# A two-part encoder kernel on eight cores: another order, and other places in memory, where attention ends and the gated merge begins

### What is the reference?

```python
h = _rmsnorm(x, norm_gain[l])
z = h @ w_in[l]
a_in, a_gate, q, k, v, b_gp, g_logits = jnp.split(z, splits, axis=-1)
y_a = (_multiscale_pool(a_in, w_pool[l], pool_scale[l]) * jax.nn.silu(a_gate)) @ w_proj_a[l]
# att: three groups of 8 heads of 64, dilation 1, 4, 16, 129 keys each; the groups are
# combined by their softmax denominators: sum over g of (P_g V_g) / sum over g of denominator_g
att = _dilated_attention(q.reshape(shp), k.reshape(shp), v.reshape(shp), rel_bias)
y_b = (att * jax.nn.silu(b_gp)) @ w_proj_b[l]
gates = jax.nn.sigmoid(g_logits.reshape(B, S, 2, D) + b_gate[l])
merged = gates[:, :, 0] * y_a + gates[:, :, 1] * y_b
x = x + merged @ w_out[l]
return _rmsnorm(x, final_gain)        # D_MODEL = 1024, x: (4, 8192, 1024) float32
```

### Which lines change?

- Denominator rows are sent to HBM before the sums of the same unit and have a semaphore of their own (spd). The tiles dr and sel have 16 partitions of 256 columns in the place of 8 of 512, and other addresses; two products with two selectors spread them.
- The sums of units p = 2, 3 of block 0 are read back into a region that held x tiles (XB), so their first part is asked for in step 23. The output weights WO0 and WO1, which had that region, are loaded after GpSimd's group sums of block 0, where VectorE has finished `attended(0, p)`; the other weights of the second part are asked for at other units.
- The norms of block 1, second half, run one unit later, behind the last mask; the last two pooled products and the first denominator sum run after the last sums.
- r and x tiles of block 2 are asked for before block 0 begins, those of block c + 3 at the end of block c; the norms are done by oc = 4 of their block.
- One projection moves from the last attention step to behind it (AHEAD[7:]), and block 0 begins with the first branch of two output groups.

The diff, with most of its context cut, and without the bookkeeping and the ScalarE loops that mirror the new order:

```diff
@@ -124,7 +124,7 @@
     if S == NSTEP:
-        out.append(AHEAD[2 * p + 1])
+        out += AHEAD[2 * p + 1:2 * p + 2] if p < 3 else []
     else:
@@ -140,6 +140,13 @@
     return out
+def first_branch(c, oc):
+    if c == 0 and oc < 2:
+        return (0, 1) if oc == 0 else ()
+    return (oc,) if c < 8 else ()
@@ -209,7 +216,7 @@
             self.freed[b] = ("exp", 4 * NSTEP - 1, 1 - (b - 2) // 2)
-        self.projections(AHEAD[8:], 6)
+        self.projections(AHEAD[7:], 6)
         for b in (6, 7):
@@ -415,10 +422,9 @@
-    dr = [at(f"dr{i}", o, [8, T], F32) for i, o in enumerate((RB, QB, QB + 2048))]
-    sel = at("sel", PSB, [8, T], F32)
-    obx = [[at(f"ox{p}{g}", o, [128, T], F32) for g, o in enumerate(row)]
-           for p, row in enumerate(((VB + 8704, VB + 10752, VB + 12800), (VB + 14848, QB + 4096, QB + 6144)))]
+    dr = [at(f"dr{i}", VB + 13824 + 1024 * i, [16, 256], F32) for i in range(3)]
+    sel = at("sel", PSB, [16, 2 * T], F32)
+    obx = [[at(f"ox{p}{g}", XB + 6144 * p + 2048 * g, [128, T], F32) for g in range(3)] for p in range(2)]
     merged = [at(f"merged{i}", o, [128, 8, T], BF16) for i, o in enumerate((VB + 8704, QB + 4096))]
@@ -490,8 +496,8 @@
     CONV.update({(8 + n, 1): (2, n) for n in range(6)})
-    LOADW = {(8, 2): "AG", (13, 2): "GA1", (13, 3): "GB0", (14, 2): "BG", (14, 3): "GA0", (15, 1): "GB1",
-             (16, 1): "PAB0", (17, 1): "PAB1", (23, 0): "WO0", (23, 1): "WO1"}
+    LOADW = {(8, 2): "AG", (12, 1): "GA1", (13, 1): "GB0", (14, 1): "BG", (15, 1): "GA0", (16, 1): "GB1",
+             (17, 1): "PAB0", (18, 1): "PAB1"}
     lw_need = {n: 16 for n in LAST_W}
@@ -569,8 +575,6 @@
             for j in range(2):
-                SP.dma_start(out=os_d.ap()[g, p, 64 * j:64 * j + 64, o:o + 512],
-                             in_=odb[k][64 * j:64 * j + 64, j, :]).then_inc(sem(("spl", k)), 16)
                 h = 2 * p + j
@@ -582,7 +586,10 @@
                     row = row.rearrange("p (r a n) -> p r a n", r=2, n=16)
-                SP.dma_start(out=dst, in_=row).then_inc(sem(("spl", k)), 16)
+                SP.dma_start(out=dst, in_=row).then_inc(sem(("spd", k)), 16)
+            for j in range(2):
+                SP.dma_start(out=os_d.ap()[g, p, 64 * j:64 * j + 64, o:o + 512],
+                             in_=odb[k][64 * j:64 * j + 64, j, :]).then_inc(sem(("spl", k)), 16)
@@ -600,9 +607,7 @@
             tiles, name, _ = sums_of(c, p)
-            if c == 0 and p >= 2:
-                sp.wait_ge(*K.at["pv", 95, 1])
-            elif n >= 4:
+            if n >= 4:
                 sp.wait_ge("bt", n - 1)
@@ -622,12 +627,13 @@
-            src = ds_d.ap()[g].rearrange("(h n) -> h n", h=8)
-            SP.dma_start(out=dr[g][:, :], in_=src[:, 0:512]).then_inc(sem("dr" if g < 2 else "dr2"), 16)
+            for k in range(2):
+                sp.wait_ge(("spd", k), 32 * (32, 32, 48)[g])
+            src = bass.AP(ds_d, 32768 * g, [[4096, 8], [256, 2], [1, 256]])
+            SP.dma_start(out=dr[g][:, :], in_=src).then_inc(sem("dr" if g < 2 else "dr2"), 16)
...
-            sp.wait_ge(*K.at["rp", 3])
             for g in range(3):
@@ -637,7 +643,7 @@
-            sp.wait_ge(("spl", u % 2), 64 * (u // 2 + 1))
+            sp.wait_ge(("spl", u % 2), 32 * (u // 2 + 1))
@@ -716,14 +722,11 @@
                     spill(u - 1)
-                if S == 23 and p < 2:
-                    attention_in(0, p, (0, 1))
-                if S == 23 and p == 2:
-                    pooled_in(0, 2)
-                    attention_in(0, 0, (2,))
-                if S == 23 and p == 3:
-                    pooled_in(0, 3)
-                    attention_in(0, 1, (2,))
+                if S == 23:
+                    if p >= 2:
+                        pooled_in(0, p)
+                        attention_in(0, p - 2, (2,))
+                    attention_in(0, p, (0,))
                 if S < 8 and u:
@@ -746,20 +749,20 @@
         spill(4 * NSTEP - 1)
-        attention_in(0, 2, (0,))
-        attention_in(0, 3, (0,))
         attention_in(0, 2, (2,))
-        spilled(95)
         rows_in(2)
         attention_in(0, 3, (2,))
+        r_in(2)
+        x_in(2, 0)
+        x_in(2, 1)
+        denominators_in()
         for g in range(2):
             pooled_in(1, g)
-        denominators_in()
         SP.dma_start(out=fgb[:, :], in_=fg_d.ap().partition_broadcast(128)).then_inc(sem("fgb"), 16)
...
             for oc in range(8):
-                if oc == 0 and c + 2 < 8:
-                    r_in(c + 2)
+                if oc in (1, 3) and c + 2 < 8:
+                    x_in(c + 2, (oc + 3) // 2)
                 if c + 1 < 8:
@@ -772,8 +775,10 @@
                         res_in(7, ti)
-                if oc % 2 == 0 and c + 2 < 8:
-                    x_in(c + 2, oc // 2)
+                if oc == 6 and c + 3 < 8:
+                    r_in(c + 3)
+                    x_in(c + 3, 0)
+                    x_in(c + 3, 1)
                 if c == 1 and oc == 0:
@@ -961,11 +966,12 @@
-            pe.wait_ge("sel", 1)
+            pe.wait_ge("sel", 2)
             pe.wait_ge("rec0", 1)
             out = fill(("rp", p))
-            ins = PE.matmul(out, lhsT=sel[0:8, 128 * p:128 * p + 128], rhs=dr[0][0:8, :],
-                            start=True, stop=True)
+            for k in range(2):
+                ins = PE.matmul(out[:, 256 * k:256 * k + 256], lhsT=sel[0:16, 512 * k + 128 * p:512 * k + 128 * p + 128],
+                                rhs=dr[0][0:16, :], start=True, stop=True)
             filled(ins, ("rp", p))
@@ -1033,15 +1039,15 @@
             values(4 * NSTEP - 1, half)
-        for key in AHEAD[8:]:
+        for key in AHEAD[7:]:
             project(key)
...
             for oc in range(8):
-                if c < 8:
-                    gates(c, oc, 0)
-                    branch(c, oc, 0)
+                for i in first_branch(c, oc):
+                    gates(c, i, 0)
+                    branch(c, i, 0)
                 if 1 <= c < 7:
@@ -1361,7 +1367,8 @@
             if u >= 2:
-                dve.wait_ge(("spl", u % 2), 64 * (u // 2))
+                dve.wait_ge(("spl", u % 2), 32 * (u // 2))
+                dve.wait_ge(("spd", u % 2), 32 * (u // 2))
             DVE.tensor_copy(out=odb[u % 2][:, :, :], in_=od[:, :, :]).then_inc(sem("od"), 1)
@@ -1369,8 +1376,8 @@
             dve.wait_ge("drsum", g - 1)
-            total = dr[0][:, :].rearrange("h (b m r) -> h b m r", b=2, r=r)
-            DVE.tensor_tensor(out=total, in0=total, in1=dr[g][:, :].rearrange("h (b r m) -> h b m r", b=2, r=r),
+            total = dr[0][:, :].rearrange("h (m r) -> h m r", r=r)
+            DVE.tensor_tensor(out=total, in0=total, in1=dr[g][:, :].rearrange("h (r m) -> h m r", r=r),
                               op=ALU.add).then_inc(sem("drsum"), 1)
@@ -1467,6 +1474,9 @@
                     mask(u, 1)
+                    if S == 23 and p == 3:
+                        for dc in range(4, 8):
+                            normed(1, dc)
                     if (S, p) in BATCH_AT:
@@ -1481,18 +1491,15 @@
                         pooled(0, 1)
-                    if p == 2:
-                        for dc in range(4, 8):
-                            normed(1, dc)
-                    if p == 3:
-                        pooled(0, 2)
-                        pooled(0, 3)
-                        first_denominators(1)
         sums(4 * NSTEP - 1)
-        DVE.tensor_copy(out=sel[:, :].rearrange("k (h f) -> k h f", f=64),
-                        in_=identf[0:8, 0:8].unsqueeze(2).to_broadcast([8, 8, 64])).then_inc(sem("sel"), 1)
-        for key in AHEAD[8:13]:
+        pooled(0, 2)
+        pooled(0, 3)
+        first_denominators(1)
+        for k in range(2):
+            DVE.tensor_copy(out=sel[:, 512 * k:512 * k + 512].rearrange("q (h f) -> q h f", f=64),
+                            in_=identf[0:16, k:16:2].unsqueeze(2).to_broadcast([16, 8, 64])).then_inc(sem("sel"), 1)
+        for key in AHEAD[7:13]:
             evac(key)
@@ -1501,8 +1508,8 @@
             for oc in range(8):
-                if c < 8:
-                    gated(c, oc, 0)
+                for i in first_branch(c, oc):
+                    gated(c, i, 0)
                 if 1 <= c < 7:
@@ -1510,7 +1517,8 @@
                 if c + 2 < 8:
-                    normed(c + 2, oc)
+                    for dc in ((0, 1), (2,), (3, 4), (5,), (6, 7), (), (), ())[oc]:
+                        normed(c + 2, dc)
                 if c == 0 and oc in (1, 4):
@@ -1627,6 +1635,9 @@
             group_sums(0, p)
+        pool.wait_ge("bt", 4)
+        load_last("WO0")
+        load_last("WO1")
         for c in range(8):
```

More of the change, by code:

```diff
@@ L219, in __init__ @@
             for oc in range(8):
-                if c < 8:
[L221 to L224, removed]
+                for i in first_branch(c, oc):
+                    self.fill(("ga", c, i), 8)
+                    self.fill(("ya", c, i), 8)
```

(6 more changed lines are left out.)

### Where does the old version spend its time?

The page is one execution under the profiler, slowest core; times in us unless marked ns, Lnnn a source line. Parts: engine busy times, 40 slices in busy tenths (PEclk is TensorE's granted clock), DMA queues, the critical chain, the costliest instruction groups (busy, mean ns, idle before and its releaser), DMA issues.

```text
span 1504.7 us, 23533 instructions; the slowest of 8 cores (1464.7 to 1504.7 us)
## 1 busy us (share of the span) xinstructions
PE 1350.7 (90%) x7724; PEld 670.1 (45%) x7872; DVE 788.5 (52%) x1182; ACT 599.6 (40%) x825; POOL 303.1 (20%) x236
## 2 busy tenths in 40 slices
PE   0869999899999999699999977979999999999995
PEld 0334444444555554355555543434444444444442
DVE  1434554454555554354556565655665665664633
ACT  2225555554543333233233331224444444444444
POOL 0100111111023213000000013333242423242410
PEclk9969999999999999899999997989999999999998
DMA  9825866665687677977465185557586757564621
GB/s 226 202 64 120 191 171 176 172 176 134 140 157 155 125 148 125 144 140 149 83 140 120 36 183 131 108 151 177 149 181 150 172 148 170 158 163 125 173 105 81
DMA packets 196852, 218.98 MB, mean 146 GB/s; under 512 B 85318, under 2 KB 134207, under 8 KB 195584
## 3 DMA queue, kind: packets, MB, share of 16 engines
q1 hardware_dynamic: 155664, 141.99, 36.7%
q0 software_dynamic: 28896, 41.68, 18.7%
q10 hardware_dynamic: 12176, 33.82, 7.1%
HBM read 208.19 MB, written 50.94 MB: 172 GB/s over the span
## 4 chain that ended last, share of the span: by engine, by line
PE 69%; DMA 13%; DVE 6%; SPq 6%; issue 4%; ACT 2%; DVEq 0%; ACTq 0%; POOL 0%; POOLq 0%
PE p_pj L823 11%; PE p_pj L831 8%; PE p_od L958 5%; PE p_st L978 5%; PE p_pj L842 4%; PE p_st L823 4%; PE p_pj L839 4%; PE p_st L938 3%; PE p_st L1000 3%; PE p_pj L978 3%; PE p_st L989 2%; SPq L620 2%; PE p_od L978 2%; DMA d_scr<-s_odb 2%; DMA s_masks<-pd_scr 2%
## 5 line engine op out<-in xcount | busy, mean ns | idle before, releaser
L1130 ACT ACTIVATE s_psb<-p_st 128x1024 bf16<-128x1024 f32 x192 | 182.8, 985 | 287.9 <-PE p_st L938 167.4
L831 PE MATMUL p_pj<-s_xnb,s_ws 128*128 128x320 bf16 (+3 forms) x1003 | 165.7, 315 | 0.2
L823 PE MATMUL p_pj<-s_ws,s_xnb 128*128 128x512 bf16 x664 | 159.2, 382 | 4.4 <-issue 1.8
L1582 POOL TENSOR_TENSOR s_merged<-s_mg 128x512 bf16<-128x512 f32 x64 | 86.6, 1354 | 259.7 <-DVE s_mg L1408 259.7
L1357 DVE TENSOR_TENSOR s_pmb<-s_psb,s_masks 128x1024 bf16<-128x1024 bf16 x128 | 89.5, 699 | 88.4 <-ACT s_psb L1130 64.9
L1365 DVE COPY s_odb<-p_od 128x1024 f32<-128x1024 f32 x96 | 117.1, 1219 | 35.0 <-DMA d_scr<-s_odb 31.6
L958 PE MATMUL p_od<-s_pmb,s_va 128*128 128x256 bf16 (+2 forms) x960 | 104.9, 252 | 26.1 <-DVE s_odb L1365 21.2
L1592 POOL TENSOR_TENSOR s_o<-s_o,s_o 128x512 f32<-128x512 f32 x60 | 98.3, 1638 | 142.9 <-DMA s_o<-o_scr 138.3
L1550 POOL TENSOR_SCALAR s_ws<-s_stg,s_gain 128x512 bf16<-128x512 f32 x48 | 75.4, 1580 | 254.7 <-DMA s_stg<-w_in 254.7
L831 PEld LDWEIGHTS p_pj<-s_xnb,s_ws 128*128 128x128 bf16 x1008 | 92.2, 97 | 70.9 <-issue 0.3
L1263 DVE TENSOR_TENSOR s_kb<-p_pj,s_rb 128x320 bf16<-128x320 f32 (+3 forms) x126 | 65.0, 528 | 75.5 <-PE p_pj L831 74.4
(11 more groups left out here) (195 smaller groups left out, 1999.6 us busy)
## 6 DMA issues: line engine op xcount, KB each, us to landing
o_scr<-s_odb SPq DMA_DIRECT2D x192, 128.0 KB
s_o<-o_scr SPq DMA_DIRECT2D x90, 256.0 KB, 6.4
s_rowb<-x ACTq DMA_DIRECT2D x39, 512.0 KB, 10.5
s_xt<-x_nat SPq DMA_DIRECT2D x32, 512.0 KB, 6.8
s_xnb<-x_res POOLq DMA_DIRECT2D x12, 1280.0 KB, 13.8
s_xres<-x SPq DMA_DIRECT2D x28, 512.0 KB, 5.6
out<-s_xres SPq DMA_DIRECT2D x28, 512.0 KB, 3.1
s_stg<-w_in ACTq DMA_DIRECT2D x12, 1024.0 KB, 12.8
```

Of the source, the lines that this page charges most:

```text
L823: ins = PE.matmul(out, lhsT=xtokens(S, t, dc), rhs=w[:, 2, dc, :] if kind == "v" else wai[:, dc, :], start=(dc == 0), stop=(dc == 7))
L831: ins = PE.matmul(out[:, 0:n], lhsT=w[:, 0, dc, 128 * p:128 * p + 128], rhs=x[:, dc, c0:c0 + n], start=(dc == 0), stop=(dc == 7))
L1130: ACT.activation(out=psb[n % 2][:, :, 0:m], in_=st_of(u, half)[:, :, 0:m], func=AF.Exp, scale=0.125).then_inc(sem("exp"), 1)
```

### How fast was the old version?

| | before |
|---|---|
| time, median of 3 runs | 1503.22 us (1499.53 to 1508.78) |
| time of the profiled execution | 1506.63 us |
| its span, slowest core | 1504.7 us (all cores: 1464.7 to 1504.7) |
| TensorE matmul busy | 1350.7 us (90%) |
| VectorE, ScalarE, GpSimd busy | 788.5, 599.6, 303.1 us |
| TensorE in the chain that ended last | 69%; DMA 13%, VectorE 6%, SyncE queue 6%, issue 4% |
| moved by DMA | 218.98 MB, 146 GB/s |

### What happened to the run time?

Run time went up by 0.9%.

The changed kernel is slower by 0.9%: its time is 1.009 times that of the kernel before (95% interval 1.0067 to 1.0113).

The account below looks back on a forecast made before the run. The prediction took TensorE to carry the path from 870 to 1020 us, held up 28.8 us by others. Gains of 7, 6, 7 and 7 us less 3 us gave 24 us, from 1503 to 1479 us, range 1465 to 1494.

Parts of the forecast that it names:

- 7 us back for the sums (s_odb): Passage, 870 to 1020 us: of TensorE's 7.7 us standing still for the sums in s_odb, 7 us come back.
- 6 of the 9.1 us for the denominator rows: Passage: of TensorE's 9.1 us wait for s_dr, 6 us come back; the rows still follow the last sums.
- 7 of the 9.7 us for the norms of the third block: Passage: of TensorE's 9.7 us wait for s_hT, behind VectorE's wait for x tiles, 7 us come back.
- 7 us of slow clock: Two passage stretches at granted clock 0.63 and 0.74: 7 of the 9.2 us lost on matmuls come back.
- 3 us lost to the late output weights: First block: weights load beside attention sums and x tiles, where DMA share reaches 0.77; 3 us given back.
- the strongest other way: First output product: late output weights hold TensorE 25 to 30 us and lower the clock; the kernel ends near 1506 us.

### Why was the prediction wrong?

Forecast was 24 us faster, from 1503 to 1479 us; measured was 0.9% slower. The step that failed is the scope of the sum: it had terms for the passage (the stretch from the last attention scores to the first blocks) and for the output weights in block 0, and none for blocks 2 to 6. It put these at nothing without a reason, though the change also rewrote the order in which their tiles are asked for; they lost 23.4 us. The passage too brought less than forecast: of its four gains two came about and two did not.

**The main cause.** The new order of SyncE's requests inside the loop over the blocks. Each block became about 4.7 us longer: blocks 2 to 6 took 375.3 us in place of 351.9, and block 1 84.8 in place of 79.9 (means of eight cores). In blocks 2 to 6 TensorE waited 16.7 us more, and matmuls run at half clock cost 5.3 us more (11.2 us of them in place of 0.5). With only the loop's order of requests and norms put back in the changed kernel, the time was 0.9889 of the kernel before; with only that new order put into the kernel before, 1.0193 of it. With two edits to the requests alone in the changed kernel, nothing else touched, it was 0.9836, and blocks 2 to 6 took 348.2 us.

**How it works.** Two things in it hold the same place, the start of a block, where TensorE needs the last attention input (s_BT) and a bank for its sums that VectorE has emptied. First, at output groups 1 and 3 an x request stands ahead of the pooled tile's request and waits for VectorE's norms of the group before; so the pooled tile is asked for only some 4 us before its use (at 1211.69 us, used at 1215.85), and VectorE idles 3.7 us in the mean, up to twice a block (29.7 us in 8 waits on the slowest core, none in the kernel before), and arrives late. Second, at group 6, 1.25 MB of r and x for block c + 3 are asked for ahead of the residual tile and the last attention tiles of the current work; that residual tile landed 8.3 us after its request in the mean, before 6.8 us, and 6.1 us with r and x asked for last. In one profiled execution each, asking for the pooled tile first, alone, gave 6.4 us over five blocks; asking for r and x last, alone, gave 5.0 us; both gave 27.1 us. TensorE's wait for s_BT in these blocks was 12.4 us in the changed kernel, 12.6 and 13.5 us with one edit, and 2.4 us with both, which agrees with two ways to one start of which the later sets it. The whole times do not show that the edits need each other: they fell by 0.9% and 1.4% with one, and by 2.5% with both. That VectorE's queue and a DMA ring are in order is also what the Trainium skill states: its page "TensorE: Matmul & The Clock Gate" (section "Architectural detail: the array is 16× 32×32, not 1× 128×128") says that ScalarE and VectorE are strict first-in first-out, and "DMA: Bandwidth & Descriptors" (section "Queues, rings and completion order") that a DMA engine takes the descriptors of one ring in ring order. The traces agree: in the kernel before, VectorE stood 4.1 us for an x tile near 891 us, and TensorE then 6.9 us for the sums copy behind it; and in the changed kernel a residual tile landed 9.9 us after its request, behind the 1.25 MB that were asked for first.

**What the loop had to give.** The kernel before ran its blocks in 70.4 us. A block is 8 groups of 40 matmuls, and the chain of work that ended last has 8 of them in 1.73 us, in lines such as this (start, length, what):

```profile
1027.01 1.73 PE p_st L978 x8
```

So by this trace 69.2 us is what TensorE needs for a block at full clock. An earlier x tile could bring back 1.2 us a block at most, and any request order that makes TensorE wait could only lose. This bound was to be read from the trace of the kernel before.

**Point by point.**
- *7 us back for the sums (s_odb).* About right: the wait went from 7.7 to 1.5 us on the slowest cores, and the time between the last scores and block 0 from 43.9 to 32.4 us.
- *6 of the 9.1 us for the denominator rows.* About right: mean of the cores 9.7 before, 3.4 after.
- *7 of the 9.7 us for the norms of the third block.* Wrong. The wait for s_hT went, but s_BT was next in line: in block 1 TensorE stood 8.3 us for s_hT before and 12.7 us for s_BT after. With only the requests for r and x at the end of each block moved behind the attention tiles, the wait is 8.0 us and block 1 takes 79.8 us, as before (79.9). Removing a wait paid nothing, since another of the same length lay under it.
- *7 us of slow clock.* Wrong. Two stretches of 20 us have granted clocks of 0.67 and 0.66, before 0.63 and 0.74; in them 17.20 and 7.71 us of matmuls lose 5.7 and 2.6 us against full clock (busy time times what the clock lacks of 1), 8.3 in all, before 9.2. The clock fell beside a stop of TensorE, and two stops of 5.3 and 13.1 us are left. In the mean of the cores, from the last scores to the end of block 1, matmuls at half clock fell from 20.6 to 14.1 us, which gives back 3.3 us.
- *3 us lost to the late output weights.* Not shown, and at most about 1 us: with 1/16 of them loaded, block 0 took 43.1 in place of 43.6 us, block 1 79.0 in place of 79.6, and the wait in block 1 was 7.8 in place of 8.2 us. The DMA share of 0.77 that was read as the first block's is that of 980 to 1000 us, behind the start of block 1 at 976.0; on the slowest core of the changed kernel the weights moved from about 910 to 930 us. Nor did the strongest other way, output weights that hold the first output product, take place: in no core did TensorE wait for them.
- *Not in the sum:* the blocks of the loop, 23.4 us lost; and perhaps 5 to 6 us won ahead of the last scores, where the six kernels with the new weight-load times and the new order of the rows averaged 871.7 us (866.9 to 876.0) and the two without 877.5. TensorE's waits for s_odb there were 11.1 us before and 6.6 us after. Which part of the change did it was not tried.

Had the loop been left alone, the kernel would still have missed 24 us: with the loop's order put back it is 1.1% faster (0.6 to 1.7%), some 17 us, and the stages that the sum was about, from the last scores to the end of block 1, give 12.7 us of it. With both repairs it is 1.6% faster, 24.7 us of 1505.44, but that this is so near to the forecast is luck: it holds 3.7 us from blocks 2 to 6 and 6.8 us from ahead of the last scores, and only 11.4 us from the stages of the sum.

### What carries over to other kernels?

Give every part of a diff a line in the sum, and the parts inside a loop first: here a passage that runs once won 13.6 us up to the end of block 0, and two moved groups of requests in the loop lost 28.3 us from block 1 to block 6. Where one in-order queue asks for tiles, a request for a later block that waits on something, or that is large, belongs behind the requests that the current block needs; look at what stands behind it, not at what it brings. Before crediting the end of a wait, look for the next input of the same start: a wait that one repair leaves as it was may still go when a second is made with it. And judge what repairs are worth by the times of several executions, as the stages of one profiled execution were off by several us.

### What did the runs show that was not expected?

- TensorE's wait for s_BT in blocks 2 to 6 stayed at 12.6 and 13.5 us with either repair alone and fell to 2.4 us with both. In single profiled executions the blocks gained 6.4 and 5.0 us apart and 27.1 us together, while the times of many executions fell by 0.9%, 1.4% and 2.5%.
- Waits of some 3 us at the start of a block cost more than themselves: beside them the granted clock fell to 0.5, for 3.4 us at a time on the slowest core (6.8 us once), and 5.3 of the 23.4 us lost in blocks 2 to 6 are matmuls at that clock.
- Taking away 15/16 of 2 MB of weights, which brought the DMA share of a stretch of block 0 from 1.01 to 0.34, changed neither the wait in block 1 by more than 0.4 us nor, within its interval, the time (0.9874 against 0.9889). A high DMA share did not mean that the tile on the path was late because of it.
- The requests for a pair of spread reciprocal tiles (s_recb) held SyncE's queue for 3 to 6 us in a chain of four, and once for 8.8 us, while most others took 0.4 to 0.9 us.
